# Seven weight differences of the recurrence heads on GpSimd instead of VectorE

**Profile.** The page is one execution under the profiler, slowest core; times in us unless marked ns, Lnnn a source line. Parts: engine busy times, 40 slices in busy tenths (PEclk is TensorE's granted clock), DMA queues, the critical chain, the costliest instruction groups (busy, mean ns, idle before and its releaser), DMA issues.

```text
span 1373.3 us, 17509 instructions
## 1 busy us (share of the span) xinstructions
PE 1279.4 (93%) x6540; PEld 943.7 (69%) x6540; DVE 989.5 (72%) x962; ACT 703.0 (51%) x676; POOL 340.9 (25%) x193
## 2 busy tenths in 40 slices
PE   6989999999999989689999969999999999999994
PEld 2477888888978787649777346666666666666662
DVE  2766115655378998753535879999999999999992
ACT  2322325555364555243221157777777777777761
POOL 1022000211001000000001011356565555655422
PEclk9999999999999999799999879999999999999997
DMA  9521411113231123054153489999999999999991
GB/s 334 188 74 49 136 62 56 56 41 101 81 109 50 56 92 101 10 197 180 62 201 144 162 322 338 396 395 386 386 386 394 390 388 384 383 391 391 387 345 19
DMA packets 111840, 296.02 MB, mean 216 GB/s; under 512 B 7077, under 2 KB 33061, under 8 KB 111785
## 3 DMA queue, kind: packets, MB, share of 16 engines
q1 hardware_dynamic: 108264, 284.25, 55.6%
q0 software_dynamic: 3520, 11.01, 3.5%
HBM read 278.47 MB, written 16.78 MB: 215 GB/s over the span
## 4 chain that ended last, share of the span: by engine, by line
PE 56%; DVE 5%; ACT 1%; issue 1%; DMA 1%; POOL 0%; DVEq 0%; ACTq 0%; POOLq 0%
PE ps L1639 16%; PE ps L1640 16%; PE ps L1641 16%; PE ps L1705 3%; PE ps L1815 1%; PE ps L1928 1%; DVE w_lo L1145 1%; PE ps L1945 1%; DVE arena L1415 1%; DVE arena L1416 1%; DMA arena<-xn_rows,arena 1%; DVE arena L1247 0%; PE ps L1895 0%; PE ps L1905 0%; DVE arena L1239 0%
## 5 line engine op out<-in xcount | busy, mean ns | idle before, releaser
L1639 PE MATMUL ps<-w_hi,act_hi 128*80 128x512 f32 (+1 forms) x856 | 341.7, 399 | 11.9 <-issue 6.2
L1566 DVE TENSOR_TENSOR w_lo<-arena,w_hi 128x2048 fp32r<-128x2048 f32 x144 | 325.4, 2286 | 24.3 <-ACT w_hi L1093 17.6
L1640 PE MATMUL ps<-w_lo,act_hi 128*80 128x512 f32 (+1 forms) x856 | 338.8, 396 | 0.0
L1641 PE MATMUL ps<-w_hi,act_lo 128*80 128x512 f32 (+1 forms) x856 | 337.6, 394 | 0.0
L1093 ACT ACTIVATE w_hi<-arena 128x2048 fp32r<-128x2048 f32 x135 | 258.6, 1918 | 93.9 <-PE ps L1641 93.9
L1639 PE MATMUL ps<-act_hi,w_hi 128*128 128x320 f32 x576 | 186.9, 324 | 3.9 <-DVE arena L1403 1.9
L1639 PEld LDWEIGHTS ps<-w_hi,act_hi 128*80 128x80 f32 (+1 forms) x856 | 140.2, 164 | 72.5 <-issue 9.4
L1640 PE MATMUL ps<-act_lo,w_hi 128*128 128x320 f32 x576 | 181.5, 315 | 0.0
L1641 PE MATMUL ps<-act_hi,w_lo 128*128 128x320 f32 x576 | 181.4, 315 | 0.0
L1641 PEld LDWEIGHTS ps<-w_hi,act_lo 128*80 128x80 f32 (+1 forms) x856 | 139.7, 163 | 59.4 <-issue 0.7
L1640 PEld LDWEIGHTS ps<-w_lo,act_hi 128*80 128x80 f32 (+1 forms) x856 | 140.1, 164 | 55.7 <-issue 0.7
(11 more groups left out here) (206 smaller groups left out, 1717.6 us busy)
## 6 DMA issues: line engine op xcount, KB each, us to landing
arena<-in_w_exp_gate_dram SPq DMA_DIRECT2D x64, 1024.0 KB, 8.4
arena<-in_w_exp_up_dram SPq DMA_DIRECT2D x64, 1024.0 KB, 7.6
arena<-in_w_exp_down_dram SPq DMA_DIRECT2D x64, 1024.0 KB, 7.4
arena<-in_w_mod_dram SPq DMA_DIRECT2D x24, 1024.0 KB, 5.4
arena<-in_w_in_dram SPq DMA_DIRECT2D x18, 1024.0 KB, 5.3
arena<-in_w_in_dram SPq DMA_DIRECT2D x12, 512.0 KB, 5.1
gl_raw<-arena SPq DMA_DIRECT2D x32, 160.0 KB, 1.8
arena<-gl_raw SPq DMA_DIRECT2D x8, 640.0 KB, 10.4
```

The costliest lines, as they stand in the source:

```text
L1566: v.tensor_tensor(EWl[sl], eraw[slot], EWh[sl].bitcast(F32), ALU.subtract).then_inc(s_el, 1)
L1639: t.matmul(out, sh, mh, start=start, stop=False)
L1640: t.matmul(out, sh, ml, start=False, stop=False)
L1641: return t.matmul(out, sl, mh, start=False, stop=stop)
```

**Starting point.**

| what | before |
|---|---|
| median of 3 runs | 1371.48 us (1371.27 to 1374.66) |
| the profiled execution's own time | 1375.1 us |
| its span | 1373.3 us |
| TensorE matmul busy | 1279.4 us (93%) |
| VectorE busy | 989.5 us (72%) |
| ScalarE busy | 703.0 us (51%) |
| GpSimd busy | 340.9 us (25%) |
| L1145, all low parts outside the experts | x34, 73.5 us |

**Computes.**

```python
def hgrn2_scan(q, f, i, s0):              # chunks of 64 tokens
    def step(S, inp):
        qc, lfc, kc, vc = inp
        b = jnp.cumsum(lfc, axis=2)
        inter = jnp.einsum('bhtd,bhde->bhte', qc * jnp.exp(b), S)
        rel = jnp.where(mask, b[:, :, :, None, :] - b[:, :, None, :, :], -jnp.inf)
        attn = jnp.einsum('bhtd,bhtsd,bhsd->bhts', qc, jnp.exp(rel), kc)
        o = inter + jnp.einsum('bhts,bhse->bhte', attn, vc)
        ...
        return S, o

def mixer(h, w_in, ...):
    hq, hff, hfb, hi, hg, dq, dk, dv, gl = jnp.split(h @ w_in, split_at, axis=-1)
    o_h, s_new = hgrn2_branch(hq, hff, hfb, hi, hg, lb, hgrn_norm_w, s0)
    ...
    g = jax.nn.sigmoid((gl + b_gate).astype(jnp.float32)).astype(h.dtype)
    g_h, g_a = jnp.split(g, 2, axis=-1)
    merged = g_h * (o_h @ w_bh) + g_a * (o_a @ w_ba)
    return merged @ w_out, k, v, s_new
```

**Modification.** The low parts of ("q", 1), ("gl", 6), ("f", 2), ("q", 2), ("f", 3), ("q", 3) and ("gl", 7) are computed by GpSimd, with the same subtraction. They count on a semaphore of their own, `s_lop`, and every wait on a low part asks `split_done` which semaphore and count it needs. GpSimd now walks `STEPS` too, so that these splits stand in order with its state stores and its reciprocal roots. The split of ("f", 3), on ScalarE too, moves from level 0 of head 2 to the end of head 1, behind the drain of gate column 27.

```diff
-        LEVEL_SPLITS = {(0, 2): ("q", 1), (0, 4): ("gl", 6), (0, 6): ("f", 2), (1, 2): ("q", 2), (2, 0): ("f", 3), (2, 2): ("q", 3), (2, 4): ("gl", 7)}
+        LEVEL_SPLITS = {(0, 2): ("q", 1), (0, 4): ("gl", 6), (0, 6): ("f", 2), (1, 2): ("q", 2), (2, 2): ("q", 3), (2, 4): ("gl", 7)}
...
                 half(k, 3)
                 drain(k)
+                if h == 1:
+                    split("f", 3)
...
-        s_hi, s_lo = sem("s_hi"), sem("s_lo")
+        s_hi, s_lo, s_lop = sem("s_hi"), sem("s_lo"), sem("s_lop")
...
+        ON_POOL = [("q", 1), ("gl", 6), ("f", 2), ("q", 2), ("f", 3), ("q", 3), ("gl", 7)]
+        first_on_pool = SPLITNO[ON_POOL[0]]
...
+        def split_done(key):
+            n = SPLITNO[key]
+            if key in ON_POOL:
+                return s_lop, n - first_on_pool + 1
+            return s_lo, n + 1 - (len(ON_POOL) if n > first_on_pool else 0)
...
-            for h in range(H):
-                pool.wait_ge(s_so, 2 * (h + 1))
-                pool.dma_start(new_state[0, 0, :, h].rearrange("d k e -> k d e"), SO).then_inc(s_st, 16)
-                pool.wait_ge(s_rd5, h + 1)
-                rroot(rs5, ss5, P, s_r5, 5)
+            def lo_pool(key):
+                w = width(key)
+                pool.wait_ge(s_hi, SPLITNO[key] + 1)
+                h_, l_ = hl(key)
+                g.tensor_tensor(l_[:, 0:w], rawv(key)[:, 0:w], h_[:, 0:w].bitcast(F32), ALU.subtract).then_inc(s_lop, 1)
+
+            for st in STEPS:
+                if st[0] == "sp" and st[1] in ON_POOL:
+                    lo_pool(st[1])
+                elif st[0] == "states":
+                    h = st[1]
+                    pool.wait_ge(s_so, 2 * (h + 1))
+                    pool.dma_start(new_state[0, 0, :, h].rearrange("d k e -> k d e"), SO).then_inc(s_st, 16)
+                elif st[0] == "sqr":
+                    pool.wait_ge(s_rd5, st[1] + 1)
+                    rroot(rs5, ss5, P, s_r5, 5)
...
                 if k in ("sp", "lo"):
-                    lo(st[1])
+                    if st[1] not in ON_POOL:
+                        lo(st[1])
...
-                    pe.wait_ge(s_lo, SPLITNO[("f", h)] + 1)
+                    pe.wait_ge(*split_done(("f", h)))
```

More of the change, by code:

```diff
@@ L643, in rawv @@
             return raw[RAWNO[key] % NRAW]
+        ON_POOL = [("q", 1), ("gl", 6), ("f", 2), ("q", 2), ("f", 3), ("q", 3), ("gl", 7)]
+        first_on_pool = SPLITNO[ON_POOL[0]]
+        assert [k for k, _, sp in PIECES if sp][first_on_pool:first_on_pool + len(ON_POOL)] == ON_POOL
+        def split_done(key):
[3 more added lines that the diff above has]
+            return s_lo, n + 1 - (len(ON_POOL) if n > first_on_pool else 0)
         def hl(key):
@@ L691, in load @@
                     if old in SPLITNO:
-                        sp.wait_ge(s_lo, SPLITNO[old] + 1)
+                        sp.wait_ge(*split_done(old))
                     else:
@@ L782, in _ @@
                 if n == NRE - NRAW:
-                    sp.wait_ge(s_lo, len(SPLITS))
+                    sp.wait_ge(s_lo, len(SPLITS) - len(ON_POOL))
+                    sp.wait_ge(s_lop, len(ON_POOL))
                     sp.wait_ge(*used[("mod", LATE[-1], 1)])
@@ L1648, in rows_group @@
                 key = (kind, g, s)
-                pe.wait_ge(s_lo, SPLITNO[key] + 1)
+                pe.wait_ge(*split_done(key))
                 wh, wl = both(key, 4)
@@ L1793, in _ @@
                     _, h, b = st
-                    pe.wait_ge(s_lo, SPLITNO[("q", h)] + 1)
+                    pe.wait_ge(*split_done(("q", h)))
                     wh, wl = both(("q", h), 8)
```

**After the run.** New time over old: 1.0057, so slower.

| what | before | after |
|---|---|---|
| median | 1371.65 us (1371.27 to 1376.23, 5 runs) | 1383.45 us (1379.63 to 1386.24, 5 runs) |
| ratio of after to before | | 1.0057, 95% interval 1.0041 to 1.0072 |
| profiled execution, its span | 1375.1, 1373.3 us | 1379.63, 1377.8 us |
| VectorE busy | 989.5 us | 996.5 us |
| ScalarE busy | 703.0 us | 702.9 us |

By the ratio the change costs 0.57%, which is 7.8 us of 1371.65 (5.6 to 9.9 by the interval). The two medians of five runs lie further apart, 11.8 us, and the two traces less, 4.5 us, as the traced execution after is the fastest of its five. The text goes by the ratio. VectorE lost seven instructions that had taken 73.5 - 60.6 = 12.9 us, and yet it is busy for 7 us longer: some of its other instructions have grown by about 20 us.

A forecast was written before the change was run, and what follows sets the result against it. VectorE was taken to bound heads 0 to 2; 18 us blocked plus 1.9 for the moved conversion less 12.9 freed made about 7 to 8 us slower. Forecast 1379 us, 1366 to 1389 for 8 times in 10.

The forecast's parts named there:

- VectorE bounds heads 0 to 2, and the seven low parts lie on that path: Heads 0 to 2: VectorE's instructions stand back to back; moving seven low parts away frees 12.9 us, nearly all critical.
- GpSimd gets in, and VectorE is blocked: Heads: VectorE waits for its own results, so GpSimd enters; VectorE's next subtraction or product stands until the low part is done.
- 25.7 us held, 17 to 19 us blocked: Heads: seven low parts on GpSimd hold the port 25.7 us, of which 17 to 19 us block VectorE.
- The estimate of half VectorE's speed: GpSimd's wide subtractions were assumed to run at half VectorE's speed, so seven parts hold the port 25.7 us.
- The third taken off: Deduction from 25.7 us for operations reading PSUM and the low part of f 3 falling into a wait; leaves 17 to 19.
- The moved conversion, 1.9 us: Start of head 2: ScalarE's conversion of f 3, moved ahead of the exp that releases head 2, adds 1.89 us.
- Which operations are held: Heads: GpSimd's reads and VectorE's two-input operations were expected to exclude each other; no size given for one-input operations.
- The sum: Whole kernel: 18 us blocked plus 1.9 for the conversion less 12.9 freed, about 7 to 8 us slower.

**Why the prediction was right, and where it was off.**

**The main cause.** GpSimd's subtraction and VectorE's two-input operations exclude each other. Each of the seven low parts held one VectorE instruction until it was done: the seven grew by 19.2 us, while VectorE was relieved of 12.9 us. With GpSimd's subtraction cut to 8 columns and all else kept, the stretches vanished and the kernel took 1363.2 us instead of 1383.45, a difference of 20.3 us. With GpSimd only writing for as long as it had subtracted, the two-input operations kept their 0.82 us, and the kernel took 1365.99 us. So it is not the late low part and not the new order of GpSimd's steps.

**VectorE bounds heads 0 to 2, and the seven low parts lie on that path.** Right. With the subtractions all but gone heads 0 to 2 took 156.5 us instead of 167.1, a gain of 10.6 us, close to 12.9 less the 1.8 us that VectorE waits for the moved conversion.

**GpSimd gets in, and VectorE is blocked.** Right. It rested on GpSimd's copies of one element in the expert loop, which took 6603 ns instead of 884. The Trainium skill, "SBUF — State Buffer", section "Who interferes with whom", says that a VectorE instruction with two SBUF inputs contends with a GpSimd instruction that reads SBUF, and not with one that only writes. The traces agree on both halves: up to 5.11 us beside a subtraction, 0.83 us in the middle of a fill.

**The size: 25.7 us held, 17 to 19 us blocked.** Measured 26.9 and 19.2 us. The estimate of half VectorE's speed was close (4957 and 2373 ns against 2.29 and 1.23 us). The Trainium skill, "GPSIMD Engine Reference", section 3.1, has 4497 ns for an addition of 2048 elements; the subtraction was 10% above that. Each of the four wide parts began while a two-input operation of VectorE had 0.4 to 0.7 us still to run, and ended 4.4 to 4.5 us after that operation, so GpSimd seems to have waited for it. The third taken off was 29%, and for the reasons given: 2.7 us of the part of f 3, most of which fell into VectorE's wait; 2.0 us of the last of the seven, which ran beside an operation already under way and a COPY_PREDICATED; and 3.0 us of the other five, beside operations that read PSUM or were under way, or a pause.

**The moved conversion, 1.9 us.** This term was counted in full, and the times of whole runs neither confirm nor exclude it. It does delay head 2 (VectorE's wait rose from 0.39 to 2.21 us), but moved alone it left the kernel at 1.0001 of before (0.9985 to 1.0017), an interval of 2 us to either side. With the low part of f 3 moved too, on VectorE, the kernel took 1378.49 us, 1.0046 of before; a trace shows 2.0 us of that in heads 0 to 2, and the rest stays open. And with the split of f 3 back in its place and the low parts on GpSimd the kernel took 1382.08 us, no better than with the move. GpSimd's subtractions make a loss of this size without it.

**Which operations are held.** The prediction spoke of VectorE's two-input operations only. A TENSOR_SCALAR with one input was held as well, at 3.78 instead of 0.61 us, 3.2 of the 19.2 us.

**The sum.** It was put at 7 to 8 us; its own terms, 17 to 19 us blocked plus 1.9 less 12.9, give 6.0 to 8.0. The ratio gives 7.8 us (5.6 to 9.9), the two medians of five 11.8, and heads 0 to 2 in the traces 8.8. The median of 1383.45 us lies 4 us above the forecast of 1379, inside 1366 to 1389. Executions of one kernel scatter by several us (those before from 1368.21 to 1377.41), and part of that was seen to be TensorE's clock: in two traces of one kernel the granted clock in head 3 was 0.87 and 0.79, and the spans differ by 4.2 us. So the mechanism is confirmed, and an agreement of the total to within one microsecond is partly luck.

**What to carry to other kernels.**

An idle GpSimd is no free second VectorE: before an elementwise operation is moved there, look at what VectorE runs beside it. If those are two-input operations on SBUF, one of them stands for as long as GpSimd reads. Such a move can cost less where VectorE waits anyway or reads PSUM: here the part of 4.75 us that began shortly before a wait held VectorE for 2.0 us, the two of its size in head 0 for 4.3. No run here shows one that pays. In a trace this hides inside the busy time, as instructions of one line with very different lengths, and not as a wait.

**What the runs showed of the hardware.**

- A one-input TENSOR_SCALAR of 128x640 was held by GpSimd's subtraction (3.78 us) and also by pure fills (2.31, 2.10 and 1.14 us instead of 0.61), which did not hold two-input operations. The Trainium skill, "SBUF — State Buffer", section "Who interferes with whom", counts `tensor_scalar` among the operations that can enter a mode using both ports and then contend with GpSimd; these rows agree.
- Who waits depended on VectorE's pauses in these rows. In the heads, where VectorE waits for its own result after each operation, GpSimd entered within one operation. In the expert loop each VectorE operation starts before the one ahead of it has ended, and a copy of one element per partition took 9.89 us beside them. GpSimd's timeline before:

```profile
887.92 1.41 POOL L861 COPY arena<-arena 64x1 uint32 x1
...
924.37 9.89 POOL L861 COPY arena<-arena 64x1 uint32 x1
934.21 0.17 POOL L862 COPY arena<-arena 16x1 uint32 x1
```

VectorE's at that time:

```profile
886.99 2.29 DVE L1566 TENSOR_TENSOR w_lo<-arena,w_hi 128x2048 fp32r<-128x2048 f32 x1
889.21 1.21 DVE L1582 TENSOR_TENSOR arena<-arena,ps 80x1024 f32<-80x1024 f32 x1
...
926.80 0.82 DVE L1577 TENSOR_TENSOR act_lo<-arena,act_hi 128x640 fp32r<-128x640 f32 x1
927.53 6.69 DVE L1566 TENSOR_TENSOR w_lo<-arena,w_hi 128x2048 fp32r<-128x2048 f32 x3
934.32 2.29 DVE L1566 TENSOR_TENSOR act_lo<-arena,act_hi 128x2048 fp32r<-128x2048 f32 x1
```

The copy that began at 924.37 ended at 934.26, in the first gap that the three last rows show, from 934.22 to 934.32. The copy at 887.92 was done at 889.33, just after a two-input operation on SBUF had ended (889.28), beside one that reads PSUM: it needed no gap.
